# One packed table word for a block's buffer, ordinal and conditions in a mixture-of-experts loop

**Profiler page.** One profiled execution on the slowest core, in us unless ns is written; L12 is line 12 of the kernel. 1 busy time (PEld: TensorE's weight loads), 2 busy tenths in 40 slices (PEclk: granted clock), 3 DMA queues, 4 the chain that ended last, 5 costly groups with the idle time before them and its releaser, 6 DMA issues.

```text
span 2997.4 us, 55690 instructions
## 1 busy us (share of the span) xinstructions
PE 2627.9 (88%) x11778; PEld 2009.8 (67%) x11779; DVE 1673.3 (56%) x3490; ACT 1061.9 (35%) x2214; POOL 907.9 (30%) x1173
## 2 busy tenths in 40 slices
PE   6898898889888749999999998999999999999960
PEld 1165665666567328877788887878787788888850
DVE  1026876786678443265554566666645654445537
ACT  1021212222211123254443455555544544444422
POOL 0022213423440433323333333333333333323326
PEclk9999898999996769999999999999999999999985
DMA  7861011011101226578887798898988787777785
GB/s 255 327 258 43 36 37 57 29 44 48 43 9 70 90 64 167 110 215 237 239 237 192 203 279 268 251 285 258 279 241 231 203 231 218 191 189 217 196 254 197
DMA packets 258266, 524.47 MB, mean 175 GB/s; under 512 B 22622, under 2 KB 156727, under 8 KB 258196
## 3 DMA queue, kind: packets, MB, share of 16 engines
q1 hardware_dynamic: 201444, 326.77, 31.8%
q0 software_dynamic: 56768, 197.06, 27.2%
HBM read 392.56 MB, written 131.92 MB: 175 GB/s over the span
## 4 chain that ended last, share of the span: by engine, by line
PE 62%; issue 10%; DVE 10%; POOL 6%; ACT 4%; DMA 4%; ACTq 2%; DVEq 1%; SPq 0%; POOLq 0%
PE zb L1492 29%; PE mx L1492 14%; DVE mx L935 5%; PE mx L1348 5%; PE tp L1505 4%; PE zb L1326 4%; POOL list_d L537 3%; PE zb L1290 3%; ACT b_wh L819 2%; DMA b_big<-in_w_ada 2%; PE zb L1441 1%; DVE b_wl L1186 1%; PE ly L1538 1%; DMA b_win<-in_w_down 1%; POOL b_pa L510 1%
## 5 line engine op out<-in xcount | busy, mean ns | idle before, releaser
L1492 PE MATMUL zb<-b_wh,b_xh 128*128 (+1 forms) x1456 | 589.8, 405 | 32.0 <-DVE b_wl L1186 27.8
L623 POOL DMA_INDIRECT acc_d<-b_ob,b_sidx x180 | 301.9, 1677 | 1001.4 <-DVE b_ob L1210 404.0
L1492 PE MATMUL zb<-b_wh,b_xl 128*128 (+1 forms) x1456 | 573.9, 394 | 0.0
L1492 PE MATMUL zb<-b_wl,b_xh 128*128 (+1 forms) x1456 | 573.0, 394 | 0.0
L1186 DVE TENSOR_TENSOR b_wl<-b_win,b_wh (+1 forms) x780 | 481.1, 685 | 153.6 <-ACT b_wh L819 153.6
L819 ACT CAST b_wh<-b_win (+1 forms) x780 | 420.7, 623 | 148.0 <-issue 125.0
L935 DVE SCALAR_TENSOR_TENSOR mx<-b_a_buf,b_wdw,mx 128x256 f32<-128x256 f32 x928 | 364.2, 483 | 0.0
L1326 PE MATMUL zb<-b_hT,b_win 128*128 128x256 f32 x1536 | 343.2, 386 | 1.1 <-DVE b_mrow L895 0.8
L1492 PEld LDWEIGHTS zb<-b_wh,b_xh 128*128 128x128 f32 x1456 | 276.7, 190 | 86.8 <-issue 34.7
L1326 PEld LDWEIGHTS zb<-b_hT,b_win 128*128 128x128 f32 x1536 | 296.8, 194 | 46.6 <-ACT b_mixP L682 1.8
L1492 PE MATMUL mx<-b_wh,b_hth 128*128 x720 | 296.6, 412 | 28.1 <-DVE b_htl L1174 26.0
(11 more groups left out here) (241 smaller groups left out, 3026.9 us busy)
## 6 DMA issues: line engine op xcount, KB each, us to landing
b_win<-in_w_gate SPq DMA_DIRECT2D x64, 1024.0 KB
b_win<-in_w_up SPq DMA_DIRECT2D x64, 1024.0 KB
b_win<-in_w_down SPq DMA_DIRECT2D x64, 1024.0 KB
b_big<-in_w_ada SPq DMA_DIRECT2D x12, 2048.0 KB, 9.3
acc_d<-b_x1b SPq DMA_DIRECT2D x1, 9216.0 KB, 36.1
b_xin<-in_x_prompt SPq DMA_DIRECT2D x16, 512.0 KB, 3.3
b_big<-in_w_ada_final SPq DMA_DIRECT2D x4, 2048.0 KB, 7.9
b_xres<-in_x_prompt SPq DMA_DIRECT2D x16, 512.0 KB
```

The costliest lines, as they stand in the source:

```text
L623: G.indirect_dma_start(acc_d, bass.IndirectOffsetOnAxis(ap=sidx[i][:, 0:1], axis=0), ob[i][:], None, compute_op=ALU.add).then_inc(S["scatb ...
L1492: last = M.matmul(o, lhs, rhs, start=(first and n == 0), stop=(final and n == len(terms) - 1))
```

**Starting point.**

- median of 3 runs: 3003.8 us (3000.74 to 3004.22)
- profiled execution: 2999.2 us, span 2997.4 us
- TensorE matmuls busy: 2627.9 us, 88% of the span
- VectorE busy: 1673.3 us, 56%
- ScalarE busy: 1061.9 us, 35%
- GpSimd busy: 907.9 us, 30%
- chain that ended last: TensorE 62%, issue 10%, VectorE 10%, GpSimd 6%, ScalarE 4%, DMA 4%, ScalarE's sequencer 2%
- 1400 to 1800 us (expert loop): TensorE busy 388.71 us of 400, DMA share 0.80

**Computes.**

```python
# 64 experts, top 8 per token, assignments sorted by expert into blocks of 128 rows
def one_block(args):
    tok_b, gate_b, e = args
    xb = xpad[tok_b]                                       # (128, 1024)
    hb = jax.nn.silu(xb @ w_gate[e]) * (xb @ w_up[e])      # (128, 256)
    return (hb @ w_down[e]) * gate_b[:, None]              # (128, 1024)
out = lax.map(one_block, (tok, gate, block_e))
routed = jax.ops.segment_sum(out, tok)
```

**Change tried.** The integer table has two rows instead of five: the list column, and one word per block, 4 * ordinal + 2 * goes_on + begins. The buffer is the complement of the ordinal's lowest bit, as before, but is worked out in registers from the word. ScalarE loads one word a turn where it loaded three values. VectorE loads one where it loaded four, and ahead of the hidden block's product, where it had loaded the ordinal. TensorE loads the word of two blocks where it loaded two values of each. The conditions of the branches mask the word.

```diff
--- before.py
+++ after.py
@@ -44,12 +44,14 @@
 MAXB = EB + (T * TOPK) // P + NE
 NBT = MAXB + 7
 NORD = NE + 1
+BEGINS, GOES_ON, FLAGS = 1, 2, 4
 UG, UD = KD, KE * D // 512
 UW = UG + UD
 FB = 4
 FA = 8
 FPRE = 8
 NX = 4
+WORDS = FLAGS * NE + 1
 NTURN = (MAXB - 1) // 4
 SBLK = 16
 CREP = NE * EB // 16
@@ -141,7 +143,7 @@
     ident = sb("ident", [P, P]); ones = sb("ones", [P, P]); half = sb("half", [P, 1])
 
 
-    btab = sb("btab", [1, 5, NBT], I32)
+    btab = sb("btab", [1, 2, NBT], I32)
     ctab = sb("ctab", [1, NORD], I32)
 
     win = sb("win", [P, KD, DIN])
@@ -813,6 +815,12 @@
             act.wait_ge(S["ht_filled"], b + 1)
             A.copy(hth[:].rearrange("p k t -> p (k t)"), ly[:, 0:DE]).then_inc(S["ht_hi"], 1)
 
+        def word_of(b):
+            return act.value_load(btab[0:1, 1, ds(b, 1)], min_val=0, max_val=WORDS - 1)
+
+        def next_buffer(word):
+            return ((word >> 2 & 1)) * -1 + 1
+
         def round_w(sn, units):
 
             for u in units:
@@ -835,17 +843,16 @@
                 b, j, i = 4 * q + 2 * half + 1 + h, (1 + h) % 2, (2 * half + h) % NX
                 silu(b, j)
                 gx(b + 1)
-                sn = act.value_load(btab[0:1, 2, ds(b, 1)], min_val=0, max_val=1)
-                begins = act.value_load(btab[0:1, 3, ds(b, 1)], min_val=0, max_val=1)
-                goes_on = act.value_load(btab[0:1, 4, ds(b, 1)], min_val=0, max_val=1)
-                with act.If(begins > 0):
+                word = word_of(b)
+                sn = next_buffer(word)
+                with act.If((word & BEGINS) > 0):
                     landed.wait(S["w_landed"])
                     round_w(sn, range(UG))
                 act.wait_ge(S["o_filled"], b)
                 wait(act, S["scatb"], 16 * (b - NX))
                 A.copy(ob[i][:, 0:512], mx[0][:]).then_inc(S["o_act"], 1)
                 ht(b)
-                with act.If(goes_on > 0):
+                with act.If((word & GOES_ON) > 0):
                     round_w(sn, range(UG, UW))
 
         turn(0, 0)
@@ -1137,28 +1144,31 @@
         chain(V.tensor_tensor(t3, t3, mk, ALU.mult))
 
         t5, t6 = tabf[0:1, 5, :], tabf[0:1, 6, :]
-        V.tensor_copy(btab[0:1, 1, :], t3)
         V.tensor_scalar(t2, t3, float(NE), None, ALU.is_lt)
         V.memset(t4, 0.0)
         chain(V.memset(t5, 1.0))
-        V.tensor_single_scalar(btab[0:1, 2, :], btab[0:1, 1, :], 1, ALU.bitwise_and)
         chain(V.tensor_tensor(t5[:, 1:NBT], t3[:, 1:NBT], t3[:, 0:NBT - 1], ALU.subtract))
 
         chain(V.tensor_scalar(t6, t5, -1.0, 1.0, ALU.mult, ALU.add))
         chain(V.tensor_tensor(t4[:, 1:NBT - 1], t6[:, 1:NBT - 1], t5[:, 0:NBT - 2], ALU.mult))
         chain(V.tensor_tensor(t6[:, 1:NBT - 1], t5[:, 1:NBT - 1], t5[:, 2:NBT], ALU.mult))
         chain(V.tensor_tensor(t4[:, 1:NBT - 1], t4[:, 1:NBT - 1], t6[:, 1:NBT - 1], ALU.add))
-        V.tensor_tensor(btab[0:1, 3, :], t5, t2, ALU.mult)
-        V.tensor_tensor(btab[0:1, 4, :], t4, t2, ALU.mult)
-        t3i = btab[0:1, 2, :]
-        V.tensor_scalar(t3i, t3i, -1.0, 1.0, ALU.mult, ALU.add).then_inc(S["tables_ready"], 1)
+        chain(V.scalar_tensor_tensor(t4, t4, 2.0, t5, ALU.mult, ALU.add))
+        chain(V.tensor_tensor(t4, t4, t2, ALU.mult))
+        V.scalar_tensor_tensor(btab[0:1, 1, :], t3, float(FLAGS), t4, ALU.mult, ALU.add).then_inc(S["tables_ready"], 1)
         dve.wait_ge(S["tables_ready"], 1)
 
         nblk = dve.value_load(ctab[0:1, NE:NE + 1], min_val=EB, max_val=MAXB)
 
-        def hidden(b, j, i):
-
-            own = dve.value_load(btab[0:1, 1, ds(b, 1)], min_val=0, max_val=NE)
+        def word_of(b):
+            return dve.value_load(btab[0:1, 1, ds(b, 1)], min_val=0, max_val=WORDS - 1)
+
+        def next_buffer(word):
+            return ((word >> 2 & 1)) * -1 + 1
+
+        def hidden(b, j, i, word):
+
+            own = (word >> 2)
             dve.wait_ge(S["sg_ready"], b + 1)
             V.scalar_tensor_tensor(hh[:], sgx[j][:], xg[i][:, ds(D + own, 1)], zb[j][:, DE:2 * DE], ALU.mult, ALU.mult).then_inc(S["hh_ready"], 1)
 
@@ -1189,7 +1199,7 @@
         rest_w(0, range(UG))
         gx(0)
         rest_w(0, range(UG, UW))
-        hidden(0, 0, 0)
+        hidden(0, 0, 0, word_of(0))
         gx(1)
         rest_w(1, range(UG))
         ht(0)
@@ -1198,18 +1208,17 @@
             for h in range(2):
                 b, j, i = 4 * q + 2 * half + 1 + h, (1 + h) % 2, (2 * half + h) % NX
                 dve.wait_ge(S["ht_filled"], b)
-                hidden(b, j, (2 * half + 1 + h) % NX)
+                word = word_of(b)
+                hidden(b, j, (2 * half + 1 + h) % NX, word)
                 gx(b + 1)
-                sn = dve.value_load(btab[0:1, 2, ds(b, 1)], min_val=0, max_val=1)
-                begins = dve.value_load(btab[0:1, 3, ds(b, 1)], min_val=0, max_val=1)
-                goes_on = dve.value_load(btab[0:1, 4, ds(b, 1)], min_val=0, max_val=1)
-                with dve.If(begins > 0):
+                sn = next_buffer(word)
+                with dve.If((word & BEGINS) > 0):
                     rest_w(sn, range(UG))
                 dve.wait_ge(S["o_filled"], b)
                 wait(dve, S["scatb"], 16 * (b - NX))
                 V.tensor_copy(ob[i][:, 512:1024], mx[1][:]).then_inc(S["o_dve"], 1)
                 ht(b)
-                with dve.If(goes_on > 0):
+                with dve.If((word & GOES_ON) > 0):
                     rest_w(sn, range(UG, UW))
 
         turn(0, 0)
@@ -1505,11 +1514,9 @@
                     last = M.transpose(tp[h][:, kk * P:(kk + 1) * P], xg[j][:, k * P:(k + 1) * P], ident[:])
                 last.then_inc(S["gx_filled"], 1)
 
-        def buffer_of(b):
-            return pe.value_load(btab[0:1, 2, ds(b, 1)], min_val=0, max_val=1) * -1 + 1
-
-        def ordinal_of(b):
-            return pe.value_load(btab[0:1, 1, ds(b, 1)], min_val=0, max_val=NE)
+        def place_of(b):
+            word = pe.value_load(btab[0:1, 1, ds(b, 1)], min_val=0, max_val=WORDS - 1)
+            return (word >> 2 & 1), (word >> 2)
 
         def gate_up(b, j, sl, o):
 
@@ -1547,8 +1554,8 @@
         def turn(q, half):
             for h in range(2):
                 b, j, i = 4 * q + 2 * half + 1 + h, (1 + h) % 2, (2 * half + 2 + h) % NX
-                sl_d, o_d = buffer_of(b - 1), ordinal_of(b - 1)
-                sl_g, o_g = buffer_of(b + 1), ordinal_of(b + 1)
+                sl_d, o_d = place_of(b - 1)
+                sl_g, o_g = place_of(b + 1)
                 gx(b + 1, i, 16 * q + 16 * (1 + half))
                 down(b - 1, sl_d, o_d)
                 ht(b)
```

**Estimate beforehand.** TensorE bounds the expert loop, idling for late weight and hidden-block low halves. Gains of 18 to 22 and 10 us, less 2 to 5 and 3 to 5 us, sum to -22 us: 2982 us, most likely 2966 to 2998.

**Outcome.** Faster: a run takes 1.8% less time than it did.

The changed kernel took 2948.5 us (median of 4 runs, 2948.03 to 2953.92) against 3004.0 us before: ratio 0.9821, 95% interval 0.9804 to 0.9838, that is 49 to 59 us less. The direction was forecast; the size was 2.5 times the 22 us of the sum, outside the range. The kernel before was run again beside the experiments and took 3002.7 us next to the first four and 3006.1 us next to the last two; their ratios are against these times.

A forecast was written before the change was run, and what follows sets the result against it.

The forecast's parts named there:

- the 22 us of the sum: Over the whole kernel, the forecast's gains less its deductions: -22 us, giving 2982 us.
- What bounds the loop, and which loads stand on the path: Expert loop: TensorE sets the time; in turns beginning an expert, ScalarE's three register loads, about 0.6 us apart, delay batches.
- 25 waits of 1.04 us, 18 to 22 us: TensorE's waits for the hidden block's low half: nearly all can go, saving 18 to 22 us.
- VectorE follows ScalarE: Weight batch: VectorE, also finishing its loads, waits for ScalarE's first unit, so its batch ends about 1.2 us earlier too.
- The 9 long waits lose 1.2 us each, 10 us: TensorE's waits for fresh low halves of a weight: each of 9 shortens by 1.2 us, 10 us.
- TensorE's two dropped loads are worth nothing: TensorE in the expert loop: its two dropped loads lie behind queued matmuls, so dropping them gains nothing.
- Register operations, 2 to 5 us lost: Cutting buffer and ordinal from the word: 64 ns operations once or twice more per unit and before TensorE's first matmul.
- The rival in which these operations made the kernel slower by 28 us: Extra operations not hidden ahead of 180 down projections (23 us) and eight units in 34 turns (35 us): about 3032 us; slower 0.07.
- Late weights giving 3 to 5 us back: Where weights land late (23.0 us over 15 waits), an earlier start only waits longer, giving 3 to 5 us back.
- the two deductions that did not show: Losses set against the gain: extra register operations, 2 to 5 us, and waits for late weights, 3 to 5 us.

**Why the prediction had the direction and missed the size.**

The main cause of the 55 us: in the turns that begin an expert, ScalarE and VectorE each did three register loads, one behind another, between splitting the gathered rows and splitting the eight weight units of the new expert (the batch), and TensorE's down product waited at the end of that. With one load on ScalarE and none on VectorE at that place the batch starts 1.04 us earlier on ScalarE and 1.07 us earlier on VectorE, the product is late in 8 turns and not in 54, and 38.8 us of the loop's 52.3 us come from there. Putting back ScalarE's loads alone, or VectorE's alone, brought 2996.4 and 2995.6 us, nearly the 3002.7 us that the kernel before took beside them.

Point by point:

- **What bounds the loop, and which loads stand on the path: right.** The prediction named late splits on VectorE in turns that begin an expert, and three loads at 0.6 us each on ScalarE. The recorded part is 0.28 us of load and some 0.2 us of register operations and a range check; the rest of the 0.6 us, about 0.1 us, lies between the records. The Trainium skill, Perfetto Trace Analysis, section Sequencer-only Instruction (DRAIN, etc), says that the profiler records only the execution of such an instruction, not its fetch; this trace agrees, with that 0.1 us between two records, so the cost is read from start to start.
- **"25 waits of 1.04 us, 18 to 22 us": the step that failed.** The prediction priced the late down products by the list of TensorE's waits for the low half of the hidden block, 26.0 us in 25 waits. They were worth 38.8 us. The list counts only idle time between modelled ends of matmuls. By the start times the down product was late in 54 turns and by 41.7 us: the list has the 22 turns late by 1.1 to 1.6 us, each about 0.25 us short, and only 3 of the 32 turns late by 0.2 to 0.7 us. These 15.7 us are most of the miss of this term; the other 3 us are that only 2.9 us of delay stayed, where the forecast left 4 to 8. The 22 long delays hold 30.3 us, and each has a slow VectorE load (0.85 to 1.55 us against 0.30) ahead of the batch: much of the cost sat in slow loads, and taking loads out of that place took these with them. Where the product is still late after the change, in 8 turns, ScalarE's one load was slow in 6 (1.12 to 1.83 us).
- **"VectorE follows ScalarE": only half of it.** VectorE's own loads ended about when ScalarE's first unit did. Had the change left them, most of the gain would have been gone (2995.6 us with them alone put back). The trace names ScalarE as releaser in either case.
- **"The 9 long waits lose 1.2 us each, 10 us": right in size, but by luck.** TensorE's nine long waits for the low halves of a weight, ahead of the gate and up product, lost 6.6 us together, 0.7 us each. Another 4.7 us came from what the prediction didn't have: TensorE ran part of the product behind such a wait at its lower clock in 8 turns before and in 5 after, which cost about 1.6 us each time.
- **"TensorE's two dropped loads are worth nothing": wrong.** With them alone put back the kernel took 2960.7 us, 12 us more. A usual load hides behind queued matmuls, and so does a slow one early in the turn. One of 1.1 us or more that stood last ahead of the next row transposes held these up by 0.5 to 1.2 us, in four turns before, in four with the loads put back (3.9 us) and in none of the changed kernel.
- **Register operations, 2 to 5 us lost: hidden here, not small.** With every load put back and the word kept the kernel took 3020.2 us, 14 us above the 3006.1 us of the kernel before beside it. In the changed kernel VectorE's split ends about 0.7 us before it is needed in most batch turns, so the 0.1 to 0.2 us of masks and shifts fall into slack. The rival in which these operations made the kernel slower by 28 us counted 34 turns with a batch, which are the listed waits; the loop has 63 such turns, and on ScalarE's rounding line the operations came once per batch and not once per unit.
- **Late weights giving 3 to 5 us back: not seen.** ScalarE's waits for weights did not grow (23.0 us before, 7.4 and 6.8 us after).

Beyond the forecast came 19 us from the late down products, 7 to 8 us from the two deductions that did not show, 3.6 us from TensorE's loads and 1 us from the nine waits, 31 us together. The loop's gain of 52.3 us lay 30 us above the forecast 22.

Not settled: what makes a load slow. Of 537 ScalarE loads in the loop before, 31 took over 0.5 us; some 20 of these began within 0.3 us ahead of or during the roughly 1 us of GpSimd's issue of a row gather, against about 100 of the 497 that took up to 0.4 us. In the changed kernel it is 22 of 24 against 20 of 155. It's an association; no run moved the gathers. Of the 12 us for TensorE's loads, the 3.9 us in four turns are traced to a slow load; why the others came isn't shown.

**What to carry to other kernels.**

Price register loads that stand between two pieces of engine work at their start-to-start distance and at their slowest instance, on every engine that meets at the same semaphore, and count delayed starts of the bounding engine rather than idle time. A list of waits that goes by modelled ends misses short delays; start-to-start distances have them. Such a chain costs only beyond the slack behind it: here three loads on each engine were past it in all 54 turns, and two in 13 of them. Moving loads to an earlier place helps only where that place has room in every turn, slow loads included: with ScalarE's three and VectorE's three moved the kernel took 2971.8 us, with fewer loads 2948.5 us.

**What the runs showed of the hardware.**

- A register load from on-chip memory mostly takes 0.28 us (ScalarE) to 0.31 us by the trace. From one load to the next it is 0.62 us on ScalarE, 0.71 to 0.73 us on VectorE and 0.76 us on TensorE (medians, kernel before).
- Of the three loads ahead of the batch 6% of ScalarE's and 12% of VectorE's took over 0.5 us in the loop before, up to 1.6 us, and sometimes on two engines at the same time (1.444 us on ScalarE and 1.449 us on VectorE, both from 1596.5 us).
- The two engines' delays were of about one length and lay side by side: with either one left the gain is 6 to 7 us (2996.4 and 2995.6 us, 3002.7 us before), with neither 55 us.
- Behind 8 of nine waits of 3.2 to 3.7 us (by start times) TensorE ran seven or eight matmuls at the lower clock, 0.63 us each and not 0.39, and lost 1.5 to 1.65 us on top of the wait; in the changed kernel, with waits of 2.3 to 3.1 us, behind 5 of nine.
